# Identity products on TensorE between the router and the first expert

### What is the reference?

```python
def hierarchical_moe(x, w_rg, b_rg, w_re, b_re, w_gate, w_up, w_down):
    p_group = jax.nn.softmax((xt @ w_rg + b_rg).astype(jnp.float32), axis=-1)
    pg_top, g_sel = lax.top_k(p_group, 1)
    le = (jnp.einsum('nd,gde->nge', xt, w_re) + b_re).astype(jnp.float32)
    le_sel = jnp.take_along_axis(le, g_sel[:, :, None], axis=1)[:, 0]
    pe_top, e_sel = lax.top_k(jax.nn.softmax(le_sel, axis=-1), TOP_K_INNER)
    pe_top = pe_top / jnp.sum(pe_top, axis=-1, keepdims=True)
    gates = pg_top * pe_top
    expert_ids = g_sel * EXPERTS_PER_GROUP + e_sel
    y = grouped_expert_ffn(xt, expert_ids, gates, w_gate, w_up, w_down)

    def expert_block(args):
        xb, e = args
        h = jax.nn.silu(xb @ w_gate[e]) * (xb @ w_up[e])
        return h @ w_down[e]
```

### Which lines change?

Inside `moe(l)`, for both layers, TensorE gets products of the constant identity with itself. Their result goes to bank 1 of PSUM and is read by nobody; the first expert's hidden product overwrites the bank later. There are 20 before the wait for the picked experts, 8 before the wait for the slot table, and 18 between the slot products and the wait for the first gathered rows (the last two only in the first pass of a layer). Nothing else is changed.

```diff
                 route(TILES - 1)
+                def idle_products(n):
+
+                    for _ in range(n):
+                        T.matmul(ps[:, 1, 0:PARTS], ident, ident, start=True, stop=True)
+                idle_products(20)
                 pe.wait_ge(s.picked_done, 1)
...
                 def steps(b, first_pass=False):
+                    if first_pass:
+                        idle_products(8)
                     pe.wait_ge(s.hot_ready, b + 1)
...
                     last.then_inc(s.fetch_ps, 1)
+                    if first_pass:
+                        idle_products(18)
                     first, last_i = b * (N_EXPERTS // 2), N_EXPERTS // 2 - 1
                     transpose_rows(first, 0, (first + 1) * 16)
```

### Where does the old version spend its time?

One profiled execution on the slowest core, in us unless ns is written; L12 is line 12 of the kernel. 1 busy time (PEld: TensorE's weight loads), 2 busy tenths in 40 slices (PEclk: granted clock), 3 DMA queues, 4 the chain that ended last, 5 costly groups with the idle time before them and its releaser, 6 DMA issues.

```text
span 1524.1 us, 22429 instructions
## 1 busy us (share of the span) xinstructions
PE 1438.0 (94%) x8675; PEld 783.7 (51%) x8675; DVE 618.1 (41%) x1251; ACT 317.1 (21%) x667; POOL 190.3 (12%) x253
## 2 busy tenths in 40 slices
PE   7999999599999999999989999996999999999997
PEld 5644555354554554555445666453555555455453
DVE  3488332424334334334334456124334333333333
ACT  2120430011211211211111366000211211211120
POOL 2425200101001001000004400001001000000100
PEclk9999899699999999999999989997999999999999
DMA  8300440599999999999910160427999999999994
GB/s 312 124 28 0 171 176 32 205 406 419 419 418 420 420 419 421 419 420 420 406 40 1 51 231 2 186 79 307 412 418 420 419 419 420 419 420 420 420 421 166
DMA packets 82160, 446.84 MB, mean 293 GB/s; under 512 B 20338, under 2 KB 21394, under 8 KB 32944
## 3 DMA queue, kind: packets, MB, share of 16 engines
q1 hardware_dynamic: 76976, 437.54, 70.3%
q0 software_dynamic: 5120, 8.41, 1.5%
HBM read 448.01 MB, written 6.29 MB: 298 GB/s over the span
## 4 chain that ended last, share of the span: by engine, by line
PE 91%; DVE 4%; issue 1%; ACT 1%; DMA 1%; POOL 0%; SPq 0%; DVEq 0%; POOLq 0%; ACTq 0%
PE ps L1371 30%; PE ps L1124 16%; PE ps L1429 15%; PE ps L1393 10%; PE ps L1202 5%; PE ps L1354 3%; PE ps L1138 2%; PE ps L1148 2%; PE ps L1161 2%; DVE x_res L1009 2%; PE ps L1381 1%; PE ps L1325 1%; PE ps L1114 1%; PE ps L1172 1%; DMA x_res<-in_x_dram 1%
## 5 line engine op out<-in xcount | busy, mean ns | idle before, releaser
L1371 PE MATMUL ps<-ring,buf 128*64 128x256 f32 x2816 | 325.0, 384 | 1.8 <-DVE buf L983 1.8
L1371 PEld LDWEIGHTS ps<-ring,buf 128*64 128x64 f32 x2816 | 199.9, 138 | 115.7 <-issue 24.1
L1124 PE MATMUL ps<-w_mix,buf 128*128 128x512 f32 (+3 forms) x704 | 250.7, 515 | 0.5 <-DVE buf L768 0.4
L1393 PE MATMUL ps<-buf 128*128 128x512 bf16 x768 | 191.2, 386 | 10.1 <-DVE x_res L1009 6.3
L1124 PEld LDWEIGHTS ps<-w_mix,buf 128*128 128x128 f32 x704 | 133.7, 192 | 107.3 <-issue 89.8
L1009 DVE TENSOR_TENSOR x_res<-x_res,ps 128x512 f32<-128x512 f32 x256 | 170.9, 688 | 40.9 <-PE ps L1393 39.9
L1429 PE MATMUL ps<-ring,buf 128*64 128x512 f32 x704 | 155.9, 595 | 6.1 <-issue 5.9
L993 DVE TENSOR_TENSOR buf<-buf,ps 128x256 f32<-128x256 f32 x64 | 27.0, 422 | 318.4 <-PE ps L1371 318.4
L1371 PE MATMUL ps<-w_mix,buf 128*64 128x256 f32 x1280 | 146.5, 382 | 0.0
L1393 PEld LDWEIGHTS ps<-buf 128*128 128x128 bf16 x768 | 61.1, 98 | 123.1 <-DVE x_res L1009 47.4
L1371 PEld LDWEIGHTS ps<-w_mix,buf 128*64 128x64 f32 x1280 | 90.2, 137 | 51.8 <-issue 9.8
(11 more groups left out here) (150 smaller groups left out, 1156.3 us busy)
## 6 DMA issues: line engine op xcount, KB each, us to landing
ring<-in_w_gate_dram SPq DMA_DIRECT2D x44, 2048.0 KB, 26.8
ring<-in_w_up_dram SPq DMA_DIRECT2D x44, 2048.0 KB, 24.3
ring<-in_w_down_dram SPq DMA_DIRECT2D x44, 2048.0 KB, 27.1
w_mix<-in_w_gate_dram SPq DMA_DIRECT2D x20, 2048.0 KB, 25.1
w_mix<-in_w_up_dram SPq DMA_DIRECT2D x20, 2048.0 KB, 24.3
w_mix<-in_w_down_dram SPq DMA_DIRECT2D x20, 2048.0 KB, 28.8
w_mix<-in_w_out_dram SPq DMA_DIRECT2D x2, 4096.0 KB, 13.1
ring<-in_w_in_dram SPq DMA_DIRECT2D x1, 6144.0 KB, 27.7
```

Source lines behind the costliest of these rows:

```text
L1124: last = T.matmul(out, src[:, c, cols], w[:, c, lo:hi], start=c == 0, stop=c == CHUNKS - 1)
L1371: last = T.matmul(ps[CAP * hf:CAP * hf + CAP, 1 + part, 0:256], x_c, w[:, c, 256 * hf:256 * hf + 256], start=c == 0, stop=c == CHUNKS - 1)
L1393: last = T.matmul(ps[:, 6 + n % 2, :], token_hot[:, t, :], y_part[:, j, 512 * hf:512 * hf + 512], start=j == 0, stop=j == 2)
```

### How fast was the old version?

| | us |
|---|---|
| median of three runs (lowest, highest) | 1524.99 (1523.35, 1525.76) |
| profiled execution, its time | 1525.92 |
| its span in the trace | 1524.1 |
| TensorE busy | 1438.0 (94%) |
| VectorE busy | 618.1 (41%) |
| layer 0: next line's start after the eight transposes (L1114) at 260.87 | 261.75 |
| layer 0: four transposes of gathered rows (L1354), the first and the second time | 1.13, 0.75 |
| layer 1: idle before L1343, L1440, L1354 | 6.02, 2.80, 4.33 |
| layer 1: first and second block of 32 matmuls of L1371 | 4.97, 3.67 |

### Did it help?

The edit hardly moved the run time (-0.39%).

The changed kernel took 1518.76 us (median of 6 runs, 1517.02 to 1520.84), the kernel before 1524.35 us (6 runs, 1521.22 to 1525.76). The ratio is 0.9961 with a 95% interval of 0.9943 to 0.9978, so 5.9 us less (3.4 to 8.7). The profiled execution of the changed kernel took 1517.79 us, its span is 1516.0 us. L1343 is now the added product.

The account below looks back on a forecast made before the run. TensorE waits for VectorE and the gather, then works at half clock: block 1.3, transposes 0.4, slot products 0.2 us lost, 1.9 to 2.0 a layer. Two layers give 4.0 us less, 1521.2 us, range 1519.7 to 1524.8.

Parts of the forecast that it names:

- The sum: Both layers, router to experts: everything behind starts 2.0 us earlier in each layer, 4.0 us less in all, 1521.2 us.
- the first block of expert products: First block behind the gathered rows' transposes: 4.98 us at low clock where the second takes 3.67, 1.3 us lost.
- the 0.2 us that the slot products were estimated to lose: Slot products behind TensorE's waits: slowed by the half clock, an estimated 0.2 us lost in each layer.
- The overrun: Added products in the three waits: clock up at 281 us, products fit, at most 0.1 us past a wait.
- the experts give the gain back: Behind the handover: denied, since the weights' ring refills as slots come free, so experts and stream shift together.
- The strongest way to slower: Clock stays low despite the products; first transposes 6.8 us later in each layer, 1538 us; chance of slower 0.08.

### Why was the prediction right in its direction and too small in its size?

**What bounds the stretch.** The prediction said that TensorE only waits between the router and the first expert (6.03, 2.80 and 4.63 us for VectorE and the gather), that its clock is at half there, and that the loss is the slow work behind the waits. This holds, and it is the main cause of the measured gain: with the products the granted clock from 285 to 305 us is 1.00 instead of 0.50 and 0.79, the first block of 32 expert products takes 3.67 us instead of 4.98, the first transposes 0.75 instead of 1.13, the slot products 0.41 instead of 0.61. Two runs show that the clock is the cause: with as many products of 32x32 elements at the same places the clock stayed at 0.50, the block took up to 6.62 us and the kernel 1524.76 us (ratio 0.9994, interval 0.9978 to 1.0010); with the last 26 of the 46 products alone, which still had the clock up before the gathered rows came, it took 1521.80 us (ratio 0.9968, 0.9955 to 0.9981), as good as the whole change.

**The size.** Predicted were 4.0 us less and 1521.2 us, range 1519.7 to 1524.8. Measured were 1518.76 us, ratio 0.9961 (0.9943 to 0.9978), 5.9 us less; in a second series 1520.48 us, ratio 0.9969 (0.9953 to 0.9985), 4.7 us less. The sum took a loss of 1.9 to 2.0 us in each layer, and the mis-sized term in it is the first block of expert products, 1.3 us. It was read from one execution, in which the clock rose 4.7 us after the first transposes of gathered rows, and taken as fixed. It isn't: in six passes from the router to the experts, four without products and two with the small ones, the clock rose 4.7 to 8.0 us after those transposes had started, and the first block took 4.98, 4.97, 5.43, 6.33, 6.62 and 4.97 us, 5.55 on average. So 1.9 us are lost in it and not 1.3, and up to 2.95. By the Trainium skill (TensorE: Matmul & The Clock Gate, "What's actually happening") the same kernel runs another number of matmuls at the low clock from one execution to the next; these traces agree, with 4.97 to 6.62 us for the same 32 instructions. A smaller term, the 0.2 us that the slot products were estimated to lose, didn't show in what follows them: from their start to the first transposes it took 5.13 us on average without products (or with small ones) and 5.09 with the full set.

**The overrun.** The prediction had the clock rise at about 281 us, 4.7 us after the router's products began, and the products end inside their wait, with 0.1 us of overrun at most. The clock rose at about 283.5 us, 6.7 us after they began, and the 40 instructions of the first 20 products took 6.27 us. In the six such passes with the full set of products it rose 6.7 to 9.2 us after they began, and the 40 instructions took up to 7.47 us. Four of the six had the slot products in time to 0.1 us, the others 0.3 and 0.7 us late. And in one of the six the clock fell again behind the short waits that are left, with a first block of 5.36 us. Both errors work against the gain, and more than cancel the first one. On average over six passes without (or with small) products and six with the full set, the slot products start 0.2 us later, the transposes follow them as before, the block starts 0.4 us sooner behind the transposes and ends 1.6 us sooner behind its start. From the start of the last router products to the end of the first block that is 25.62 against 23.80 us, 1.8 us a layer and 3.6 in all, against the 4.0 of the sum. That these two lie so close is in part luck: errors of opposite sign.

**The rest.** From these two passes come 3.6 of the 4.7 to 5.9 us. The mis-sized block therefore does not explain why the kernel gained more than forecast; what does stays open. Both intervals hold 3.6 us, so no second cause is needed, but the runs don't exclude one of a microsecond or two. The traces show none: the span without the two passes was 1474.1 us before, 1469.9 with the small products, and 1469.3 and 1473.4 in the two traces of the whole change, a spread of 4.8 us in no order of the products. What the first pair of traces shows beyond the two passes (4.8 of 8.1 us) is not the change's as far as it can be placed: the wait for the last w_down weights in layer 0 was 2.84 us in the first trace and 1.17 to 1.32 in the seven others, two of which ran layer 0 without products or with the small ones; and the two stretches behind the last expert block take 19.96 to 21.42 and 22.95 to 24.34 us, whatever the products; the clock falls in them at changing points (from 765 to 770 us it was 0.69 before and 1.00 after, and the 18 products there took 6.05 and 4.94 us). The trace of before happened to be the longest of eight in the w_down wait and in the last stretch, the trace of after the shortest in the stretch between the layers.

**The range.** Its lower end gave the size only 1.5 us of room. The reference it stood on was the median of three runs, 1524.99 us, spread over 2.4 us; 35 later runs of the same kernel on one chip spread from 1521.3 to 1532.7. The second series of the changed kernel, 1520.48 us, lies inside the range, the first does not. Which side of the range's end a series fell on was luck of the series as much as an error of the sum.

**What was right besides.** No sign was seen that the experts give the gain back: they took 449.5 to 453.2 us from the second transposes of gathered rows to the last w_down block, with products or without, and the kernel as a whole gained no less than the two passes. That spread of 3.7 us would hide a microsecond given back. Products in layer 0 alone brought 2.9 us and in layer 1 alone 2.7, two like shares as forecast. The strongest way to slower, a clock that stays low in spite of the products and 6.8 us lost in each layer, was seen in no trace.

### What carries over to other kernels?

When TensorE waits through a long chain of other engines, look at the granted clock of the work right behind the wait: that work, and not the wait, is what idle products can buy, here about 1.8 us in each of two places. They belong right before the work that is to be fast, in the last waits of the chain; the ones in the first wait alone were worth nothing that could be measured (ratio 0.9992, 0.9980 to 1.0004), and where they run at the low clock they need nearly twice the room (3.73 instead of 2.00 us for 16 instructions) and can delay the chain. Take such a loss from several executions, since the moment at which the clock rises moves by microseconds between them (4.7 to 8.0 us after the first transposes here).

### What did the runs show of the hardware?

- The clock fell at 275.4 us in the kernel before, behind a wait of 1.62 us and 1.09 us of transposes, and the router's 3.63 us of products behind them all ran at half. TensorE had been busy without such a wait until 272.7.
- With 46 small products (32x32) in a layer TensorE counted, all its work together, as busy for 4.49 of the 10 us from 285 to 295, with the granted clock at 0.50 all through.
- Waits of 0.2 to 0.9 us ahead of the first transposes and of 0.9 behind them left the clock full up to the first block's end in five passes with the full set of products; with 0.82 and 0.88 us, no longer than in the others, they came ahead of a fall in the sixth.
- A kernel of 1525 us on one core had executions 11 us apart (35 runs), and their mean granted clocks ranged from 0.969 to 0.975, the slower runs mostly with the lower clock.
